# Sixteen experts' down product: from one float32 product per tile to three float32r passes, with the low parts made on GpSimd and one weight slot fewer in each ring

### What does this kernel compute?

```python
def hier_moe(x, w_group, b_group, w_router, b_router, w_gate, w_up, w_down):
    ...
    hid = jax.nn.silu(jnp.einsum('td,edf->tef', t, w_gate)) * jnp.einsum('td,edf->tef', t, w_up)
    hid = hid * combine[:, :, None].astype(hid.dtype)
    return jnp.einsum('tef,efd->td', hid, w_down).reshape(bsz, s, d)
```

### What was edited?

The down weights get the treatment that the gate-up weights have. ScalarE copies the whole down part of an expert to a float32r tile (two buffers), GpSimd subtracts it from the weights in two halves (one buffer), VectorE makes the low part of the transposed hidden tile, and TensorE does three matmuls of 128x128 by 128x512 for each of four output pieces, 12 in all. A slot of the down ring comes free when GpSimd is done with it, no longer when TensorE is. The gate-up ring goes from four slots to three, the down ring from three to two; the transposed tokens of the router lie in the last gate-up slot, now number 2. The router's weights move into a part of the result tile.

```diff
@@ -71,8 +71,8 @@
 NR = NG + NE
 CAP = P
 
-GU_AHEAD = 4
-DOWN_AHEAD = 3
+GU_AHEAD = 3
+DOWN_AHEAD = 2
 X_AHEAD = 3
 
 
@@ -1159,6 +1159,8 @@
 
         w_gu = sb("w_gu", [P, GU_AHEAD, 2, 2048])
         w_down = sb("w_down", [P, DOWN_AHEAD, 2048])
+        down_hi = sb("down_hi", [P, 2, 2048], F32R)
+        down_low = sb("down_low", [P, 2048], F32R)
         w_hi = sb("gu_hi", [P, 2, 2048], F32R)
         w_lo = sb("gu_lo", [P, 2, 2048], F32R)
         h2T = w_gu[:, GU_AHEAD - 1, :, :].rearrange("p a n -> p (a n)").rearrange("p (k t) -> p k t", k=KD)
@@ -1167,9 +1169,10 @@
         xT_lo = sb("xT_lo", [P, KD, P], F32R)
         act_g = sb("act_g", [P, 2, DE])
         hid = sb("hid", [P, 2, DE])
-        hidT = sb("hidT", [P, 2, 2, P])
+        hidT = sb("hidT", [P, 2, 2, P], F32R)
+        hidT_lo = sb("hidT_lo", [P, 2, 2, P], F32R)
         ye = sb("ye", [P, 2, D])
-        w_rt = sb("w_rt", [P, KD, NR])
+        w_rt = ye[:, 0, 512:512 + KD * NR].rearrange("p (k n) -> p k n", k=KD)
         logitsT = ye[:, 0, 0:T]
         lg = sb("lg", [P, NT, NR])
         sm = sb("sm", [P, 24, NT])
@@ -1207,7 +1210,8 @@
 
 def route_and_experts(nc, A, known, seen, layer, bank, C, ccols, token_bf, order_bf, par, pcol, B):
     h_tm, h2T, w_gu, w_down, w_hi, w_lo, xe, xT_hi, xT_lo = (B[n] for n in ("h_tm", "h2T", "w_gu", "w_down", "w_hi", "w_lo", "xe", "xT_hi", "xT_lo"))
-    act_g, hid, hidT, ye = (B[n] for n in ("act_g", "hid", "hidT", "ye"))
+    act_g, hid, hidT, hidT_lo, down_hi, ye = (B[n] for n in ("act_g", "hid", "hidT", "hidT_lo", "down_hi", "ye"))
+    down_low = B["down_low"]
     w_rt, lg, sm, oh_g, oh_e, el, tmp4, tmp16, chosen, place = (B[n] for n in ("w_rt", "lg", "sm", "oh_g", "oh_e", "el", "tmp4", "tmp16", "chosen", "place"))
     match, idx1, rows_of, counts, weight = (B[n] for n in ("match", "idx1", "rows_of", "counts", "weight"))
     cf, logitsT, either = B["cf"], B["logitsT"], B["either"]
@@ -1253,16 +1257,13 @@
                 sp.wait_ge(tensor.done, tensor.at("logitsT"))
                 load_gu(2, 0)
                 load_gu(2, 1)
-                load_down(2)
-                load_gu(3, 0)
-                load_gu(3, 1)
                 for e in range(NE):
                     if e + GU_AHEAD < NE:
                         for part in range(2):
                             sp.wait_ge(vector.done, vector.at(f"w_lo{part}{e}"))
                             load_gu(e + GU_AHEAD, part)
                     if e + DOWN_AHEAD < NE:
-                        sp.wait_ge(tensor.done, tensor.at(f"down{e}"))
+                        sp.wait_ge(gpsimd.done, gpsimd.at(f"down_lo1{e}"))
                         load_down(e + DOWN_AHEAD)
                     sp.wait_ge(scalar.done, scalar.at(f"y_low{e}"))
                     sp.wait_ge(vector.done, vector.at(f"y_high{e}"))
@@ -1276,12 +1277,23 @@
                 pool.memset(cf[:, 3, :], 0.0).then_inc(gpsimd.done, gpsimd.step("zeros"))
 
                 pool.wait_ge(h_stored, 16)
+                def down_lo(e):
+                    pool.wait_ge(scalar.done, scalar.at(f"down_hi{e}"))
+                    for f in range(2):
+                        cols = slice(f * D, (f + 1) * D)
+                        if e:
+                            pool.wait_ge(tensor.done, tensor.at(f"down_f{f}{e - 1}"))
+                        pool.tensor_tensor(down_low[:, cols], w_down[:, e % DOWN_AHEAD, cols], down_hi[:, e % 2, cols].bitcast(F32), ALU.subtract).then_inc(gpsimd.done, gpsimd.step(f"down_lo{f}{e}"))
+
                 for e in range(NE):
                     at = e % X_AHEAD
                     if e >= X_AHEAD:
+                        down_lo(e - X_AHEAD)
                         pool.wait_ge(tensor.done, tensor.at(f"turned{e - X_AHEAD}"))
                     pool.wait_ge(vector.done, vector.at(f"idx{e}"))
                     pool.indirect_dma_start(xe[:, at, :], None, A["h2"], bass.IndirectOffsetOnAxis(ap=idx1[:, at:at + 1], axis=0)).then_inc(xe_in[at], 16)
+                for e in range(NE - X_AHEAD, NE):
+                    down_lo(e)
                 for at in range(X_AHEAD):
                     pool.wait_ge(xe_in[at], 16 * ((NE - at + X_AHEAD - 1) // X_AHEAD))
                 forget(pool, *xe_in)
@@ -1348,21 +1360,23 @@
                         m.then_inc(tensor.done, tensor.step(f"gu{part}{e}"))
 
                 def down(e):
-                    pe.wait_ge(scalar.done, scalar.at(f"hid_out{e}"))
-                    pe.wait_ge(down_in[e % DOWN_AHEAD], 16 * (e // DOWN_AHEAD + 1))
+                    pe.wait_ge(vector.done, vector.at(f"hid_lo{e}"))
                     if e:
                         pe.wait_ge(scalar.done, scalar.at(f"y_low{e - 1}"))
                         pe.wait_ge(vector.done, vector.at(f"y_high{e - 1}"))
-                    for half in range(2):
-                        for f in range(2):
-                            at = f * D + half * 512
-                            m = mm(bank[5 + half][:, :], hidT[:, e % 2, f, :], w_down[:, e % DOWN_AHEAD, at:at + 512], f == 0, f == 1)
-                    m.then_inc(tensor.done, tensor.step(f"down{e}"))
+                    for f in range(2):
+                        pe.wait_ge(gpsimd.done, gpsimd.at(f"down_lo{f}{e}"))
+                        for half in range(2):
+                            out, cols = bank[5 + half][:, :], slice(f * D + half * 512, f * D + half * 512 + 512)
+                            mm(out, hidT[:, e % 2, f, :], down_hi[:, e % 2, cols], f == 0, False)
+                            mm(out, hidT[:, e % 2, f, :], down_low[:, cols], False, False)
+                            m = mm(out, hidT_lo[:, e % 2, f, :], down_hi[:, e % 2, cols], False, f == 1)
+                        m.then_inc(tensor.done, tensor.step(f"down_f{f}{e}"))
 
                 def turn_hidden(e):
                     pe.wait_ge(vector.done, vector.at(f"hidden{e}"))
                     if e:
-                        pe.wait_ge(scalar.done, scalar.at(f"hid_out{e - 1}"))
+                        pe.wait_ge(vector.done, vector.at(f"hid_lo{e - 1}"))
                     for f in range(2):
                         m = pe.transpose(bank[4][:, f * P:(f + 1) * P], hid[:, e % 2, f * P:(f + 1) * P], C["ident"])
                     m.then_inc(tensor.done, tensor.step(f"hid_turned{e}"))
@@ -1401,8 +1415,15 @@
                         act.activation(xT_hi[:, 4 * half:4 * half + 4, :], bank[half][:, :].rearrange("p (k s) -> p k s", k=4), ACT.Copy)\
                             .then_inc(scalar.done, scalar.step(f"turned_hi{half}{e}"))
 
+                def down_high(e):
+                    if e >= 2:
+                        act.wait_ge(tensor.done, tensor.at(f"down_f1{e - 2}"))
+                    act.wait_ge(down_in[e % DOWN_AHEAD], 16 * (e // DOWN_AHEAD + 1))
+                    act.activation(down_hi[:, e % 2, :], w_down[:, e % DOWN_AHEAD, :], ACT.Copy).then_inc(scalar.done, scalar.step(f"down_hi{e}"))
+
                 high(0, 0)
                 high(0, 1)
+                down_high(0)
                 act.wait_ge(vector.done, vector.at("group_less_max"))
                 act.activation(tmp4[:, :, :], tmp4[:, :, :], ACT.Exp).then_inc(scalar.done, scalar.step("group_exp"))
                 act.wait_ge(vector.done, vector.at("second_less_first"))
@@ -1417,17 +1438,19 @@
                 def hidden_out(e):
                     act.wait_ge(tensor.done, tensor.at(f"hid_turned{e}"))
                     if e >= 2:
-                        act.wait_ge(tensor.done, tensor.at(f"down{e - 2}"))
+                        act.wait_ge(tensor.done, tensor.at(f"down_f1{e - 2}"))
                     act.activation(hidT[:, e % 2, :, :], bank[4][:, 0:DE].rearrange("p (f s) -> p f s", f=2), ACT.Copy).then_inc(scalar.done, scalar.step(f"hid_out{e}"))
 
                 def y_out(e):
-                    act.wait_ge(tensor.done, tensor.at(f"down{e}"))
+                    act.wait_ge(tensor.done, tensor.at(f"down_f1{e}"))
                     if e >= 2:
                         act.wait_ge(y_stored[e % 2], 16 * (e // 2))
                     act.activation(ye[:, e % 2, 0:512], bank[5][:, :], ACT.Copy).then_inc(scalar.done, scalar.step(f"y_low{e}"))
 
                 turned_hi(0)
                 for e in range(NE):
+                    if e:
+                        down_high(e)
                     if e + 1 < NE:
                         high(e + 1, 0)
                     gate(e)
@@ -1584,8 +1607,13 @@
                         dve.wait_ge(tensor.done, tensor.at(f"hid_turned{e - 2}"))
                     tt(hid[:, e % 2, :], bank[2 + e % 2][:, DE:2 * DE], act_g[:, e % 2, :], ALU.mult).then_inc(vector.done, vector.step(f"hidden{e}"))
 
+                def hidden_low(e):
+                    dve.wait_ge(scalar.done, scalar.at(f"hid_out{e}"))
+                    tt(hidT_lo[:, e % 2, :, :], bank[4][:, 0:DE].rearrange("p (f s) -> p f s", f=2), hidT[:, e % 2, :, :].bitcast(F32), ALU.subtract)\
```

(6 more changed lines are left out.)

### What did one profiled run look like?

One profiled execution on the slowest core, in us unless ns is written; L12 is line 12 of the kernel. 1 busy time (PEld: TensorE's weight loads), 2 busy tenths in 40 slices (PEclk: granted clock), 3 DMA queues, 4 the chain that ended last, 5 costly groups with the idle time before them and its releaser, 6 DMA issues. The chain is left out here.

```text
span 1149.0 us, 12028 instructions
## 1 busy us (share of the span) xinstructions
PE 978.7 (85%) x4264; PEld 674.6 (59%) x4265; DVE 654.0 (57%) x963; ACT 518.8 (45%) x886; POOL 246.6 (21%) x188
## 2 busy tenths in 40 slices
PE   2999999998995699999189999999979849999960
PEld 2787676564563576666067876664546526677730
DVE  5795245444424677776459833556362357777736
ACT  5536433536213356564264463445451126655522
POOL 1454223206000211010244331430320010111001
PEclk9999999999997799999689999999999869999985
DMA  5427112201207899994562731211030289999925
GB/s 184 185 89 276 40 42 81 79 1 35 94 1 295 322 347 414 414 419 169 183 226 74 239 104 42 74 44 67 1 129 1 90 327 356 408 413 409 359 75 219
DMA packets 50782, 210.42 MB, mean 183 GB/s; under 512 B 4256, under 2 KB 18848, under 8 KB 34336
## 3 DMA queue, kind: packets, MB, share of 16 engines
q1 hardware_dynamic: 43808, 184.45, 41.8%
q0 software_dynamic: 6912, 25.17, 5.9%
HBM read 171.85 MB, written 37.75 MB: 182 GB/s over the span
## 5 line engine op out<-in xcount | busy, mean ns | idle before, releaser
L1524 DVE TENSOR_TENSOR gu_lo<-w_gu,gu_hi 128x2048 fp32r<-128x2048 f32 x64 | 146.5, 2291 | 85.8 <-ACT gu_hi L1396 85.8
L1121 POOL TENSOR_TENSOR w_lo<-ring,w_hi 128x512 fp32r<-128x512 f32 x104 | 139.2, 1350 | 241.1 <-ACT w_hi L693 241.1
L431 PE MATMUL bank<-hT_hi,w_hi 128*128 128x512 f32 x416 | 172.0, 414 | 11.2 <-ACT conv L693 5.5
L431 PE MATMUL bank<-hT_hi,w_lo 128*128 128x512 f32 x416 | 162.8, 391 | 0.0
L431 PE MATMUL bank<-hT_lo,w_hi 128*128 128x512 f32 x416 | 162.8, 391 | 0.0
L1396 ACT ACTIVATE gu_hi<-w_gu 128x2048 fp32r<-128x2048 f32 x64 | 122.3, 1913 | 73.1 <-PE bank L1293 73.1
L1293 PE MATMUL bank<-w_down,hidT 128*128 128x512 f32 x256 | 115.4, 593 | 1.5 <-ACT hidT L1421 1.5
L1293 PE MATMUL bank<-gu_hi,xT_hi 128*128 128x512 f32 x256 | 104.7, 409 | 6.5 <-DVE xT_lo L1529 6.4
L1284 POOL DMA_INDIRECT xe<-h,idx x32 | 41.8, 1305 | 294.9 <-DVE ye L1591 212.1
L1293 PE MATMUL bank<-gu_hi,xT_lo 128*128 128x512 f32 x256 | 101.1, 395 | 0.0
L1293 PE MATMUL bank<-gu_lo,xT_hi 128*128 128x512 f32 x256 | 101.0, 394 | 0.0
(11 more groups left out here) (247 smaller groups left out, 1592.1 us busy)
## 6 DMA issues: line engine op xcount, KB each, us to landing
w_gu<-in_w_moe SPq DMA_DIRECT2D x64, 1024.0 KB, 11.1
w_down<-in_w_moe SPq DMA_DIRECT2D x32, 1024.0 KB, 7.9
ring<-in_w_in SPq DMA_DIRECT2D x24, 1024.0 KB, 4.9
y<-ye SPq DMA_DIRECT2D x32, 512.0 KB, 6.8
y<-zeros SPq DMA_DIRECT2D x2, 5120.0 KB, 20.5
residual<-arena SPq DMA_DIRECT2D x2, 2048.0 KB, 11.8
ring<-in_w_out SPq DMA_DIRECT2D x4, 1024.0 KB, 4.8
arena<-residual SPq DMA_DIRECT2D x2, 2048.0 KB, 8.0
```

The costliest lines, as they stand in the source:

```text
L431: return pe.matmul(out, lhsT, rhs, start=start, stop=stop, skip_group_check=True)
L1121: pool.tensor_tensor(w_lo[:, n % 2, HALF[part], :], ring[:, slot % 2, HALF[part], at:at + P], w_hi[:, n % 2, HALF[part], :].bitcast(F32), ...
L1524: tt(w_lo[:, part, :], w_gu[:, e % GU_AHEAD, part, :], w_hi[:, part, :].bitcast(F32), ALU.subtract).then_inc(vector.done, vector.step(f"w_ ...
```

### How long did it take before?

| what | before |
|---|---|
| median of 3 runs | 1154.15 us |
| the profiled execution, its own time | 1150.7 us |
| its span | 1149.0 us |
| TensorE busy (matmul) | 978.7 us, 85% |
| VectorE busy | 654.0 us, 57% |
| ScalarE busy | 518.8 us, 45% |
| GpSimd busy | 246.6 us, 21% |
| HBM traffic over the span | 182 GB/s |

### What did the forecast say?

TensorE and the DMA queues were both taken as full, the queues allowing little below the old 10.13 us cycle. A net 0.35 us per expert, 11 us of 1154, gave 1143 us, 8 times in 10 between 1128 and 1164.

### Faster or slower?

The kernel now needs 6.7% more time.

The changed kernel takes 1231.21 us (median of 4 runs, 1227.87 to 1236.68) against 1153.95 us before: ratio 1.067, 95% interval 1.0617 to 1.0723. It is slower by 77 us. The profiled execution took 1233.41 us.

The account below looks back on a forecast made before the run.

Parts of the forecast that it names:

- the weak spot: Down load: issued when GpSimd is done, about half a cycle before ScalarE wants it, landed after 7.9 us; ScalarE stands still there.
- The sum: Per expert: TensorE about 0.8 us less, queues allowing little below the old cycle, added work elsewhere fitting; 0.35 us net taken.
- net gain of 0.35 us per expert: Expert loop: value taken between TensorE's 0.8 us and nothing, 11 us of 1154.
- The way to the other side: Loads land late every cycle or GpSimd slows VectorE: cycle 10.7 us, total 1172 us; slower by over 0.5%: chance 0.20.
- Slots given up: Each ring loses one slot; with two down and three gate-up slots, loads might land late in every cycle.
- their added work fits: Per expert, VectorE gets about 0.4 us on 7.3; GpSimd gets 5.4 us where it had little to do.
- TensorE and the queues: Per expert: TensorE about 0.8 us less, cycle near 9.3 us; queues need 10.1 us for 4.19 MB at 415 GB/s.
- the lead of the loads: Lead built by the deep rings: with queue gaps in first experts and at the end, all that can become time.

### Why was the prediction wrong?

I forecast 1143 us, faster by 1%; it is 1231 us, slower by 6.7%.

**The main cause.** Two down slots are too few once ScalarE has to copy the down weights at the head of each step, ahead of the gate-up weights. The load is issued only behind the result of the expert before and two gate-up loads, lands 11.8 us after its issue, and everything of the next step waits for it in ScalarE's order: a ring over two experts of 25.8 us, 12.9 us per expert where 10.1 had been. ScalarE waited 96.8 us for down loads. With a third down slot and nothing else added that wait was 0.0 and the kernel took 1169.1 us, 62 of the 77 us back. No run moved ScalarE's copy to a later place in its step, so what its place alone costs is not shown.

**Where the forecast failed: the wait for the late down load had no term in the sum.** I saw this load as the weak spot: issued when GpSimd is done, half a cycle (5 us) before ScalarE wants it, and landing after 7.9 us. By these two numbers ScalarE would stand still for some 3 us in each step. The sum charged nothing for that and let a net gain of 0.35 us per expert stand. Measured, ScalarE waited 96.8 us over 32 experts, 3.0 us each. That the two agree is luck, for both numbers were taken from the wrong place. SyncE issues in program order, so the load waits for the store of the previous result, not for GpSimd alone: one was issued at 488.20 us, 1.7 us after that store and 0.17 us after GpSimd was done. ScalarE was ready for it 9.1 us later and could start only after 12.9. And 7.9 us was the landing of a load that stood nearly alone. In the kernel before it was issued 7 us after one gate-up pair and 3 us ahead of the next:

```profile
447.72 1.55 SPq L1241 DMA_DIRECT2D w_gu<-in_w_moe  x2
454.98 0.33 SPq L1244 DMA_DIRECT2D w_down<-in_w_moe  x1
...
457.88 1.68 SPq L1241 DMA_DIRECT2D w_gu<-in_w_moe  x2
```

Right behind 2 MB of gate-up the landing is 11.8 us. With the down load issued ahead of the pair it landed after 8.0 us and the kernel took 1196.5 us; there the load waited for GpSimd, until 1.5 us after the store. The Trainium skill (DMA: Bandwidth & Descriptors, Queues, rings and completion order) says that a DMA engine consumes the descriptors of a ring in ring order; the exchange of 11.8 and 9.2 us for 8.0 and 11.8 us between the two kinds of load agrees.

**The way to the other side was named and priced five times too low.** I gave it 10.7 us per cycle, 0.55 more than before; it took 12.9, or 2.8 more. A wait added to a cycle is not absorbed by slack elsewhere if it closes a ring; here the ring's full length over two experts, halved, was the cycle. The trace after gives the chain: 11.2 us from the landing to the next store, 1.7 us to the issue, 12.9 us to the landing, 25.8 in all. Before the run the last of these had to be estimated, and the 11.1 us that gate-up loads took to land in the kernel before were nearer than 7.9.

**Slots given up: a loss only together with the new user.** The old kernel with three gate-up and two down slots took 1157.1 us (ratio 1.0021). A fourth gate-up slot in the changed kernel gave 1241.5 us in its one run, no gain.

**GpSimd and VectorE: that their added work fits was wrong too.** The sum took 5.4 us for GpSimd and no slowing of VectorE; the slowing stood only in the way to the other side. GpSimd took 6.8 us, and VectorE's subtraction rose from 2.29 to 2.80 us. With 64 of every 1024 columns subtracted on GpSimd, and the other low parts left out, it fell back to 2.29 us and the kernel to 1209.1 us. In the kernel with the third slot the same edit made the step from 1.0134 to 0.9942 of the time before. There this pair kept the gain away: in two cycles of 10.03 and 10.07 us, in which no engine waited for a load, VectorE was busy 19.3 of 20.1 us. With GpSimd's work cut as well, five cycles took 9.47 us each, TensorE busy throughout. So with the third down slot kept, the change still does not gain; no run had both rings at their old length.

**TensorE and the queues: right, and worth little.** I forecast 0.8 us less per expert on TensorE, a cycle near 9.3 us while the lead of the loads lasts, and 10.1 us behind it. Twelve float32r matmuls start between 467.88 and 470.49 us and the next work at 470.71, 2.8 us for the 3.6 before. With the third slot and the cut low parts, so with neither new cost, some cycles did take 9.47 us, but the mean was still 10.0 us (stores at 409.78 to 529.43 us, twelve cycles), because 4.19 MB per expert at 415 GB/s are 10.1 us. That kernel gained 6.6 us over the one before on its chip, 0.2 us per expert where I had put 0.35; little stood on the credit side against the ring.

**The clock took its part too.** After a gap of TensorE of 3.6 us (492.5 to 496.2) its granted clock was 0.50 for the next 4 us, and two small transposes took 0.69 us instead of 0.42. The mean from 430 to 520 us fell from 1.00 to 0.89. This follows from the waits: with the third slot it was 1.00 again.

### What carries over to other kernels?

When a ring of buffers gets a new user, walk the whole ring before pricing the change: landing, the user's place in its engine's order, what its lateness delays, the release, what the issuing engine still does before the next load, and the bytes that stand ahead in the queue. Length divided by slots is the cycle that this ring allows (25.8 us and two slots here), and it has to be compared with the busiest resource. If memory for one slot is to be had, give it to the ring whose load is waited for, not to the one with the most bytes: 1 MB more for the down ring gave 62 us, 2 MB more for gate-up nothing. And an engine that looks idle at 21% may still slow its neighbour, up to where the neighbour sets the cycle.

### What did the runs show of the hardware?

How GpSimd and VectorE block each other can be read to a tenth of a microsecond in one cycle of the changed kernel. VectorE's subtraction of 128x2048 starts at 482.84 and would take 2.29 us; GpSimd's half tile runs until 483.58, and VectorE is done at 485.77, which is 2.19 us after that. GpSimd's next half (128x1024) starts at 483.58, takes 2.35 us when alone (the shortest of the 32 of that layer), and ends at 488.03, 2.26 us behind VectorE's end. VectorE's comparison that starts at 486.69, 0.68 us alone, ends at 488.58, 0.55 us behind GpSimd's. So here the one that starts later waits for the other to finish. The subtraction of 479.10, which began ahead of GpSimd's first half at 479.69, kept its 2.29 us. The operations on VectorE with one input from PSUM did not lengthen: the hidden product took 0.42 us in both kernels. The smallest operations lost most by share: near the end of a layer a product over 128x64 took 1.75 us in the mean and up to 2.3 us with the third slot, 0.22 us before.

The Trainium skill (SBUF — State Buffer, Who interferes with whom) states this: a VectorE instruction with two SBUF inputs contends with a GpSimd instruction that reads SBUF, and one with at most one SBUF input, outside the 2-port performance modes, does not. The trace agrees on both, 2.93 us against 2.29 and 0.42 us against 0.42.
